# Ten sums of the first MLP products, and the order of the first two products, in a two-layer fp32 transformer trunk

## The chip, the cores and the metric

The kernel runs on one core of one Trainium2 chip. The metric is the device time of one execution in microseconds (us); of several runs the median is taken.

## The reference, cut to what matters

Both layers of the trunk end with the same kind of MLP on 1024 rows of 1024 values, in float32:

```python
def rms_norm(x, g):
    xf = x.astype(jnp.float32)
    y = xf * lax.rsqrt(jnp.mean(xf * xf, axis=-1, keepdims=True) + EPS)
    return (y * g.astype(jnp.float32)).astype(x.dtype)

def sq_relu_mlp(h, w_up, w_down):      # w_up 1024 x 4096, w_down 4096 x 1024
    u = jax.nn.relu(h @ w_up)
    return (u * u) @ w_down

for l in range(DEPTH):                 # DEPTH = 2
    ...                                # attention of layer l, its output through w_o, added to x
    x = x + sq_relu_mlp(rms_norm(x, mlp_norm_g[l]), mlp_w_up[l], mlp_w_down[l])
```

The change touches only the step from the attention's output projection into the first products with `w_up`, once per layer.

## The kernel before, in words

**Parts and precision.** A matmul here takes operands of a reduced float32 format. So each operand is split in two: ScalarE (ACT) copies it into that format (the high part, helper at L1075), VectorE (DVE) subtracts the copy from the original (the low part, L1609). A product is the sum of three matmuls, high by high, high by low and low by high (`three`, L2279; all are recorded under `mm`, L2277).

**Products.** The MLP's large matrix products are cut in blocks of two by two and done by a Winograd scheme with seven products per block pair, called A11, S1, S2, A12, S3, A22 and S4. The names beginning with S need sums: of the activations' quarters (tile `quad`, sums T1, T2, T4 and a difference that overwrites the quarter `h12`) and of the weights' quarters (`w_quad`; sums in `w_sum` or in place). Each product is four chunks (`kp` 0 to 3) of three matmuls over 512 columns, twelve in all. Chunk `kp` uses the activations' unit `kp`. Units 0 and 1 are ready long before; units 2 and 3 are made at the very end of the output projection, in seven slots each (one per product): ACT's `unit_hi` (L1355) and DVE's `unit_lo` (L1946).

**Order.** Each engine works through a list written out by hand, in order, and waits on counting semaphores. In the MLP a counter `k` runs over the products' places: 0 is A11 of block pair 0, then S1, S2, A12, S3 (place 4), A11 of pair 1 (5), A22 (6), S4 (7), S1 of pair 1 (8), S2 (9), A12 (10), S3 (11) and so on. At step `k` each engine does what `ops_at`, `act_ops_at` and a few `if` lines give it.

**The end of the output projection.** TensorE (PE) makes eight panels of x-sized output. DVE adds each to the old x (`add_x`, L1950, into `xs`), ACT scales it with the norm's gain into `quad` (`scaled`, L1368) and squares it (`squares`, L1374). GpSimd (POOL) adds the squares (`add_square`, L924, recorded at L927) and makes the sums of `quad` for all units (`minus`, recorded at L930), and the sums of the weights of pairs 0 and 1 (`sum_weights`, L937; adds at L944, differences at L930). The last panel comes in two halves, right half first.

**The first products.** PE does places 0 to 3, then `sum_squares` (L2565: sixteen matmuls of one column that add the squares over partitions), then place 4 and on; after place 7 `spread_factors` (L2572). Products share PSUM banks. S2 goes into the bank that A11 leaves, S3 into the same bank after S2. So PE waits, in `wait_bank` (L2596), before S2 for the first, before S3 for the second copy of that bank that ACT makes (`up_read`, L1409, counter `u_copied`). ACT does these copies in its own order: at its step 2 it splits the weights of S4 (`op_of_weights(7)`, which waits for the sum S4), at its step 3 it makes the second copy. The lines that matter:

```python
# ACT, in the loop over k
if at in (3, 5, 7):
    up_read(n, at // 2)
...
for place in act_ops_at(k):            # place k + 5
    op_of_weights(place)
# PE, wait_bank, kinds S2, S3, A22
pe.wait_ge(u_copied, 4 * NU * seg + 4 * n + {"S2": 1, "S3": 2, "A22": 3}[kind])
```

DVE splits in its own order: at its steps 0 to 3 the slots 3 to 6 of units 2 and 3 and one split of weights (`op_of_weights(k + 4)`) each. At the changes between slices of `w_down` DVE already makes the sums of weights itself (`sums_of_turn`, L2049); POOL leaves those out by `SECOND_OF_SLICE` (L167).

Of the kernel before, what the change touches and what calls it, by code (L numbers as in the profile page):

```python
# [163 lines left out]


LAST_OF_SLICE = tuple(NU + 4 * s - 1 for s in range(SLICES))
SECOND_OF_SLICE = tuple(NU + 4 * s + 1 for s in range(SLICES))  # L167


ACT_STEPS = (1, 2, 4, 4, 5, 6, 7, 7, 7, 7, 10, 10, 11, 12)  # L170
# [8 lines left out]
def trunk(nc, io):  # L179
    ctx = ExitStack()  # L180
    with ctx:
# [670 lines left out]
        def _(pool):  # L852
# [66 lines left out]
            def segment(seg):  # L919
                def clear():  # L920
                    for half in range(2):
                        pool.memset(ss[:, HALF * half:HALF * (half + 1)], 0.0).then_inc(ss_added, 1)

                def add_square(square, half, before):  # L924
                    pool.wait_ge(ss_added, before)
                    sh = ss[:, HALF * half:HALF * (half + 1)]
                    pool.tensor_tensor(sh, sh, square, ALU.add).then_inc(ss_added, 1)  # L927

                def minus(out, x, y):
                    return pool.tensor_tensor(out, x, y, ALU.subtract)  # L930

                if seg == 0:
                    pool.wait_ge(tr_ready, 144)
                else:
                    pool.wait_ge(ot_free, 32)
                clear()
                def sum_weights(n, part):  # L937

                    before = 4 * (NP * seg + n)
                    if part == 0:  # L940
                        pool.wait_ge(wq_in[n % 2], 32 * (NP // 2 * seg + n // 2 + 1))
                        if n:
                            pool.wait_ge(wop_split, products(seg, n - 1, "S2"))
                        pool.tensor_tensor(w_full(n, "S1"), quarter(n, 1, 0), quarter(n, 1, 1), ALU.add)\  # L944
                            .then_inc(wq_summed, 1)
                        pool.wait_ge(wq_summed, before + 1)
                        minus(w_full(n, "S3"), quarter(n, 0, 0), quarter(n, 1, 0)).then_inc(wq_summed, 1)
                        minus(w_full(n, "S2"), w_full(n, "S1"), quarter(n, 0, 0)).then_inc(wq_summed, 1)
                    else:
                        pool.wait_ge(wop_split, products(seg, n, "A12"))  # L950
                        pool.wait_ge(wq_summed, before + 3)
                        minus(w_full(n, "S4"), quarter(n, 0, 1), w_full(n, "S2")).then_inc(wq_summed, 1)

                def square_of(c, half):
                    return square_tile(half) if c == KC - 1 else quad[c // 2 % 2][:, (T2, T4)[half], :]

                for c in range(KC):
                    u, i = divmod(c, 2)
                    q = quad[u % 2]
                    h11, h12, h21, h22 = (q[:, TILE[t], :] for t in ((0, 0), (0, 1), (1, 0), (1, 1)))  # L960
                    if i == 0:

                        pool.wait_ge(h_ready, 16 * seg + 2 * c + 2)
                        minus(q[:, T1, :], h12, h11).then_inc(x_summed, 1)
                    if c < KC - 1:
                        for half in range(2):
                            pool.wait_ge(x_sq, 32 * seg + 2 * c + half + 1)
                            add_square(square_of(c, half), half, 36 * seg + 2 * c + half + 1)
                    if i:

                        pool.wait_ge(h_ready, 16 * seg + 2 * c + (1 if c == KC - 1 else 2))
                        pool.wait_ge(x_summed, 16 * seg + 4 * u + 1)
                        pool.wait_ge(ss_added, 36 * seg + 2 + 2 * (c + 1 if c < KC - 1 else c))
                        minus(q[:, T2, :], h22, q[:, T1, :]).then_inc(x_summed, 1)
                        minus(q[:, TILE[0, 1], :], h22, h12).then_inc(x_summed, 1)
                        if c == KC - 1:
                            pool.wait_ge(h_ready, 16 * seg + 2 * c + 2)
                        pool.wait_ge(x_summed, 16 * seg + 4 * u + 2)
                        minus(q[:, T4, :], h21, q[:, T2, :]).then_inc(x_summed, 1)
                    if c == KC - 3:  # L980
                        sum_weights(0, 0)
                for j, half in enumerate(halves_of(KC - 1)):
                    pool.wait_ge(x_sq, 32 * seg + 2 * KC - 2 + j + 1)
                    add_square(square_of(KC - 1, half), half, 36 * seg + 2 * KC)

                def last_squares(n):
                    for t in range(4):
                        m = 4 * (n - NP + 4) + t
                        pool.wait_ge(x_sq, 16 + m + 1)
                        add_square(square_tile(m), final(NP - 4 + m // 4, t)[1], 20 + m if m == 14 else 19 + m)  # L990

                for n in range(NP):
                    if n and n not in SECOND_OF_SLICE:
                        sum_weights(n, 0)
                    if n + 1 not in SECOND_OF_SLICE:
                        sum_weights(n, 1)
                    if seg == 0 and n > NP - 4:
                        if n == NP - 3:
                            clear()
                        last_squares(n - 1)  # L1000
                if seg == 0:
                    last_squares(NP - 1)
# [70 lines left out]
        def _(act):  # L1073
# [259 lines left out]
            def segment(seg):  # L1333
# [56 lines left out]
                for i in range(KC - 1):  # L1390
# [4 lines left out]
                    if i in (2, 4):  # L1395
                        for slot in range(7):
                            unit_hi(i // 2 - 1, slot)
                for k in range(5):
                    op_of_weights(k)
                scaled(KC - 1, (1,))  # L1400
                for slot in range(3):
                    for u in (2, 3):
                        unit_hi(u, slot)
                scaled(KC - 1, (0,))

                def x_bank(n):
                    return score[0][:, HALF * (n % 2):HALF * (n % 2 + 1)]
# [197 lines left out]
        def _(dve):  # L1605
# [327 lines left out]
            def segment(seg):  # L1933
# [16 lines left out]
                def add_x(i, halves=(0, 1)):  # L1950
                    u = i // 2
                    for half in halves:
# [4 lines left out]
                            dve.wait_ge(x_sq, 32 * seg + 2 * i + half - 1)  # L1957
                        add(xs[:, half, :], wo_bank[seg][i % 3][half], quad[u % 2][:, TILE[i % 2, half], :]).then_inc(xs_ready, 1)

                dve.wait_ge(o_split, seg * KC + EARLY[seg])  # L1960
                for c in range(EARLY[seg], KC):
                    dve.wait_ge(o_split_hi, seg * (KC - EARLY[0]) + c - EARLY[seg] + 1)
                    low(a_lo[:, c, :], oT[:, c, :], a_hi[:, c, :]).then_inc(o_split, 1)
                for i in range(KC - 1):
                    if i + 2 < KC and (seg or i):
                        split_panel(KC * seg + i + 2)
                    add_x(i)
                    if i in (2, 4):
                        for slot in range(7):
                            unit_lo(i // 2 - 1, slot)  # L1970
                for k in range(4):
                    op_of_weights(k)
                add_x(KC - 1, (1,))
                for slot in range(2):
                    for u in (2, 3):
                        unit_lo(u, slot)
                add_x(KC - 1, (0,))
                for u in (2, 3):
                    unit_lo(u, 2)

                def factors():

# [90 lines left out]
                for k in range(OPS + 6):  # L2073
# [20 lines left out]
                    if k < 4:  # L2094
                        for u in (2, 3):
                            unit_lo(u, 3 + k)
                    if 7 * NU <= k < OPS and k % 28 in (2, 3):
                        for part in ((0, 1) if k % 28 == 2 else (2,)):
                            sums_of_turn(k // 7 + 1, part)
                    for place in ops_at(k):  # L2100
# [174 lines left out]
        def _(pe):  # L2275
# [268 lines left out]
            def segment(seg):  # L2544
# [69 lines left out]
                    else:  # L2614
                        pe.wait_ge(y_added, y_count(seg, n, {"S2": "P1", "S3": "P6", "A22": "P7", "S4": "P5"}[kind]))

                for k in range(OPS):
                    n, kind = at_place(k)
                    slot = SLOTS.index(kind)
                    pe.wait_ge(wop_split, OPS * seg + k + 1)  # L2620
                    wait_bank(n, kind)
                    if n >= NU and n % 4 == 0:
                        pe.wait_ge(op_split, refill_splits(seg, (n - NU) // 4, 2 * slot + 1))
                    for kp in range(4):
                        if n == 0:
                            pe.wait_ge(op_split, unit_splits(seg, kp, slot))
                        cols = slice(P * kp, P * (kp + 1))
                        last = three(bank_of(n, kind), (w_part(kind, 0)[:, cols], w_part(kind, 1)[:, cols]),
                                     (x_part(slot, kp, 0), x_part(slot, kp, 1)),
                                     kp == 0 and kind in ("A11", "S1", "A12"),  # L2630
                                     kp == 3, skip_group_check=kind in ("S2", "S3", "A22", "S4"))
                    last.then_inc(prod, 1)
                    if k == 3:
                        sum_squares()
                    if k == 7:
# [268 lines left out]
```

## Time and profile before

| | us |
|---|---|
| median of three runs (2188.18 to 2189.26) | 2189.05 |
| time of the profiled execution | 2187.25 |
| its span, first to last instruction | 2184.8 |
| PE busy | 2138.0 (98%) |
| DVE busy | 1548.9 (71%) |
| ACT busy | 1139.0 (52%) |
| POOL (GpSimd) busy | 711.0 (33%) |

The profile is one execution. The profiled execution lies 2.45 us above its span and 1.8 us below the median. The chain of the work that ended last lies on PE for 77% of the span and on DVE for 7%. The two stretches that the change touches are those where the products with `w_up` begin: near 603 us in the first layer and near 1551 us in the second. A timeline row that stands for several instructions gives the length from the start of the first to the end of the last; the length of one instruction can reach past the start of the next, because engines overlap them. "Idle before" is given with what ended it.

### The profile page before, as it was taken

What the parts mean: (1) busy time and instruction counts of PE and PEld (TensorE: products, weight loads), DVE (VectorE), ACT (ScalarE), POOL (GpSimd) and SP (SyncE); (2) the same over time, 40 slices, a digit from 0 to 9 for tenths busy, and PEclk for the clock granted to TensorE, in tenths of its full rate; (3) what the DMA queues carried; (4) which work ended last, traced back from release to release, by engine and by line L of the source; (5) the groups of instructions that cost most, each with busy time, mean ns of one, the idle gap of its engine ahead of it and who ended that gap; (6) DMA issues with size and microseconds to landing.
All of it is one profiled execution on the core that took longest, in us unless ns stands there. A gap on an engine that the chain in (4) does not pass through costs nothing.

```text
span 2184.8 us, 34712 instructions
## 1 busy us (share of the span) xinstructions
PE 2138.0 (98%) x11580; PEld 1838.6 (84%) x11580; DVE 1548.9 (71%) x3023; ACT 1139.0 (52%) x2431; POOL 711.0 (33%) x1182
## 2 busy tenths in 40 slices
PE   7999999988999999999999999999999999999999
PEld 7899999977888888878888899988888888788887
DVE  6788788786586666777767757775766666876783
ACT  6566666655455455624434447664555555444342
POOL 4333433331642222132134225445622222112221
PEclk9999999999999999999999999999999999999999
DMA  7111110003424444744544111105244445754352
GB/s 220 30 30 30 30 29 23 1 21 111 130 87 159 159 155 139 280 174 168 184 139 159 63 53 49 30 11 174 92 159 159 150 139 209 260 193 147 104 188 82
DMA packets 191205, 257.72 MB, mean 118 GB/s; under 512 B 15168, under 2 KB 139584, under 8 KB 186432
## 3 DMA queue, kind: packets, MB, share of 16 engines
q1 hardware_dynamic: 191040, 255.65, 35.2%
q8 instruction: 87, 1.43, 0.3%
q14 instruction: 78, 0.64, 0.1%
HBM read 174.09 MB, written 79.69 MB: 116 GB/s over the span
## 4 chain that ended last, share of the span: by engine, by line
PE 77%; issue 9%; DVE 7%; POOLq 3%; ACT 1%; POOL 1%; DMA 1%; DVEq 0%; ACTq 0%; SPq 0%
PE score L2277 43%; PE trb L2277 15%; PE proj L2277 11%; PE pv L2277 5%; DVE xop L1609 2%; DVE xT L1935 1%; POOLq L536 1%; POOLq L538 1%; DVE w_op L1609 1%; POOL qk L905 1%; PE trb L2324 1%; DMA xop<-u_dram 1%; POOLq L534 1%; POOLq L530 1%; PE trb L2735 0%
## 5 line engine op out<-in xcount | busy, mean ns | idle before, releaser
L2277 PE MATMUL score<-xop,w_op 128*128 128x512 f32 x3840 | 889.1, 391 | 6.0 <-issue 3.3
L2277 PEld LDWEIGHTS score<-xop,w_op 128*128 128x128 f32 x3840 | 721.2, 188 | 159.2 <-issue 9.0
L2277 PE MATMUL trb<-xop,w_op 128*128 128x512 f32 x1536 | 361.9, 390 | 3.7 <-DVE xop L1609 3.7
L930 POOL TENSOR_TENSOR w_quad<-w_quad,w_sum 128x512 f32<-128x512 f32 x56 | 73.3, 1308 | 841.0 <-DVE w_op L1609 841.0
L2277 PEld LDWEIGHTS trb<-xop,w_op 128*128 128x128 f32 x1536 | 287.4, 188 | 67.0 <-issue 7.8
L1075 ACT ACTIVATE w_op<-w_quad 128x512 fp32r<-128x512 f32 (+1 forms) x336 | 212.6, 643 | 214.7 <-PE score L2277 93.2
L1609 DVE TENSOR_TENSOR w_op<-w_quad,w_op 128x512 fp32r<-128x512 f32 (+1 forms) x335 | 280.2, 840 | 41.3 <-ACT w_op L1075 41.3
L1935 DVE TENSOR_TENSOR xT<-score,xT 128x512 f32<-128x512 f32 x160 | 109.1, 686 | 145.1 <-PE score L2277 139.2
L1075 ACT ACTIVATE xop<-xop 128x1024 fp32r<-128x1024 f32 x112 | 117.2, 1054 | 61.6 <-DMA xop<-u_dram 61.3
L1075 ACT ACTIVATE quad<-score 128x512 f32<-128x512 f32 x96 | 57.3, 596 | 176.6 <-PE score L2277 174.2
L1180 ACT ACTIVATE p<-p,nm_a,slopes 128x128 f32<-128x128 f32 (+7 forms) x112 | 96.4, 863 | 90.2 <-DVE nm_a L1807 90.2
L2277 PE MATMUL proj<-wa_hi,a_hi 128*128 128x384 f32 x418 | 142.5, 341 | 0.0
L2277 PE MATMUL proj<-wa_hi,a_lo 128*128 128x384 f32 x418 | 139.9, 335 | 0.0
L2277 PE MATMUL proj<-wa_lo,a_hi 128*128 128x384 f32 x418 | 139.8, 334 | 0.0
L1609 DVE TENSOR_TENSOR xop<-xop 128x1024 fp32r<-128x1024 f32 x112 | 134.2, 1216 | 4.5 <-ACT xop L1075 4.5
L1075 ACT ACTIVATE w_op<-w_sum 128x512 fp32r<-128x512 f32 x128 | 77.1, 627 | 92.8 <-PE score L2277 30.3
L1935 DVE TENSOR_TENSOR quad<-trb,quad 128x512 f32<-128x512 f32 x64 | 44.1, 690 | 111.1 <-PE trb L2277 76.6
L2277 PE MATMUL score<-a_hi,w_op 128*128 128x512 f32 x368 | 110.3, 391 | 0.1
L1802 DVE CUSTOM_DVE_ANT_0 p<-score,dist_a 128x128 f32<-128x128 f32 (+7 forms) x112 | 80.2, 753 | 30.8 <-PE score L2277 30.6
L1938 DVE TENSOR_TENSOR quad<-quad 128x512 f32<-128x512 f32 x128 | 87.1, 701 | 9.2 <-issue 0.4
L1335 ACT ACTIVATE quad<-quad 128x512 f32<-128x512 f32 x96 | 60.1, 626 | 62.6 <-DVE quad L1935 62.6
L531 POOL TENSOR_TENSOR chain_p<-rstd_qk 128x8 f32<-128x8 f32 x96 | 19.1, 199 | 220.9 <-DVE rstd_qk L523 211.5
(331 smaller groups left out, 4298.7 us busy)
## 6 DMA issues: line engine op xcount, KB each, us to landing
xop<-u_dram SPq DMA_DIRECT2D x112, 512.0 KB, 5.4
u_dram<-quad SPq DMA_DIRECT2D x30, 1536.0 KB, 9.6
w_quad<-in_mlp_w_up SPq DMA_DIRECT2D x64, 512.0 KB, 5.5
w_quad<-in_mlp_w_down SPq DMA_DIRECT2D x64, 512.0 KB, 5.0
wa_raw<-in_a_w_qkv SPq DMA_DIRECT2D x96, 128.0 KB, 2.4
u_dram<-quad SPq DMA_DIRECT2D x34, 256.0 KB, 3.9
quad<-xT_dram SPq DMA_DIRECT2D x32, 256.0 KB, 3.7
xT_dram<-xs SPq DMA_DIRECT2D x32, 256.0 KB, 2.3
```

The source lines that it names most:

```text
L530: eng.drain()
L534: eng.drain()
L536: eng.drain()
L930: return pool.tensor_tensor(out, x, y, ALU.subtract)
L1075: return nc.scalar.activation(out, in_, ACT.Copy, scale=scale)
L1180: nc.scalar.activation(p[:, 0:keys], p[:, 0:keys], ACT.Exp, bias=nm_a[i][:, c:c + 1], scale=one(slopes, h), accum_out=ssum[par][:, c, s:s ...
L1335: return nc.scalar.activation(out, in_, ACT.Relu)
L1609: return nc.vector.tensor_tensor(out, full, hi.bitcast(F32), ALU.subtract)
L1802: nc.vector.tensor_tensor_reduce(out=p[:, 0:keys], in0=score[c][:, 0:keys], in1=dist_a[:, S - keys:S], scale=1.0, scalar=LOWEST, op0=ALU.a ...
L1935: return nc.vector.tensor_tensor(out, a, b, ALU.add)
L1938: return nc.vector.tensor_tensor(out, a, b, ALU.subtract)
L2277: return nc.tensor.matmul(out, a, b, start=start, stop=stop, **kw)
```

## The change

On POOL, the sums T2, `h12` and T4 of unit 3 (chunk 7), the three sums S1, S3, S2 of the weights of pair 0, and those of pair 1 with the S4 of pair 0 are left out. DVE does these ten per layer: pair 0's three (`first_sums`) ahead of the next to last `add_x`; the three of unit 3 (`last_sum`) between the slots 0 to 2 of the units; S4 of pair 0 and S1 of pair 1 at step 2, S3 and S2 of pair 1 at step 3 (`sums_of_turn`). The splits of weights of places 1 to 4 are moved between the slots on ACT, and those of 1 to 3 on DVE. PE does chunks 0 and 1 of A11 and of S1, then chunks 2 and 3 of A11 and of S1, and then place 2 and on as before. Nothing changes in the arithmetic, in the DMAs or in the SyncE queue's order.

```diff
-SECOND_OF_SLICE = tuple(NU + 4 * s + 1 for s in range(SLICES))
+SECOND_OF_SLICE = (1,) + tuple(NU + 4 * s + 1 for s in range(SLICES))
...
@@ POOL
-                    if i:
-
-                        pool.wait_ge(h_ready, 16 * seg + 2 * c + (1 if c == KC - 1 else 2))
+                    if i and c < KC - 1:
+
+                        pool.wait_ge(h_ready, 16 * seg + 2 * c + 2)
...
-                        if c == KC - 1:
-                            pool.wait_ge(h_ready, 16 * seg + 2 * c + 2)
...
-                    if c == KC - 3:
-                        sum_weights(0, 0)
...
@@ ACT
-                for k in range(5):
-                    op_of_weights(k)
+                op_of_weights(0)
+                op_of_weights(1)
                 scaled(KC - 1, (1,))
                 for slot in range(3):
                     for u in (2, 3):
                         unit_hi(u, slot)
+                    if slot == 0:
+                        op_of_weights(2)
+                    elif slot == 1:
+                        op_of_weights(3)
                 scaled(KC - 1, (0,))
+                op_of_weights(4)
...
@@ DVE
+                def last_sum(part):
+
+                    q = quad[1]
+                    h12, h21, h22 = (q[:, TILE[t], :] for t in ((0, 1), (1, 0), (1, 1)))
+                    if part == 0:
+                        dve.wait_ge(h_ready, 16 * seg + 15)
+                        dve.wait_ge(x_summed, 16 * seg + 13)
+                        dve.wait_ge(ss_added, 36 * seg + 16)
+                        minus(q[:, T2, :], h22, q[:, T1, :]).then_inc(x_summed, 1)
+                    elif part == 1:
+                        minus(h12, h22, h12).then_inc(x_summed, 1)
+                    else:
+                        dve.wait_ge(h_ready, 16 * seg + 16)
+                        dve.wait_ge(x_summed, 16 * seg + 14)
+                        minus(q[:, T4, :], h21, q[:, T2, :]).then_inc(x_summed, 1)
+
+                def first_sums():
+
+                    before = 4 * NP * seg
+                    dve.wait_ge(wq_in[0], 32 * (NP // 2 * seg + 1))
+                    add(w_full(0, "S1"), quarter(0, 1, 0), quarter(0, 1, 1)).then_inc(wq_summed, 1)
+                    minus(w_full(0, "S3"), quarter(0, 0, 0), quarter(0, 1, 0)).then_inc(wq_summed, 1)
+                    dve.wait_ge(wq_summed, before + 1)
+                    minus(w_full(0, "S2"), w_full(0, "S1"), quarter(0, 0, 0)).then_inc(wq_summed, 1)
...
                 for i in range(KC - 1):
+                    if i == KC - 2:
+                        first_sums()
...
-                for k in range(4):
-                    op_of_weights(k)
+                op_of_weights(0)
                 add_x(KC - 1, (1,))
-                for slot in range(2):
+                for slot in range(3):
+                    if slot < 2:
+                        op_of_weights(slot + 1)
+                    else:
+                        add_x(KC - 1, (0,))
                     for u in (2, 3):
                         unit_lo(u, slot)
-                add_x(KC - 1, (0,))
-                for u in (2, 3):
-                    unit_lo(u, 2)
+                    last_sum(slot)
+                op_of_weights(3)
...
-                    if 7 * NU <= k < OPS and k % 28 in (2, 3):
+                    if (k < 7 or 7 * NU <= k < OPS) and k % 28 in (2, 3):
                         for part in ((0, 1) if k % 28 == 2 else (2,)):
                             sums_of_turn(k // 7 + 1, part)
                     for place in ops_at(k):
                         op_of_weights(place)
...
@@ PE
-                for k in range(OPS):
+                def product_parts(k, parts):
...
+                for first in (0, 1):
+                    product_parts(first, (0, 1))
+                for k in range(OPS):
+                    product_parts(k, (2, 3) if k < 2 else range(4))
```

## Rows read from the trace of the kernel before

**Rows 1.** The page, part 1: busy us (share of the span) and instructions

```profile
PE 2138.0 (98%) x11580; PEld 1838.6 (84%) x11580; DVE 1548.9 (71%) x3023; ACT 1139.0 (52%) x2431; POOL 711.0 (33%) x1182
```

**Rows 2.** Timeline of PE, 575 to 640 us: start, us, line, operation, count, idle before

```profile
603.16 2.94 PE L2277 MATMUL score<-xop,w_op 128*128 128x512 f32 x12
...
608.68 5.60 PE L2277 MATMUL score<-xop,w_op 128*128 128x512 f32 x24
614.12 1.84 PE L2277 MATMUL proj<-ones,ss 128*128 128x1 f32 x16
616.18 10.01 PE L2277 MATMUL score<-xop,w_op 128*128 128x512 f32 x36 [0.22 <-issue]
626.03 2.88 PE L2277 MATMUL trb<-xop,w_op 128*128 128x512 f32 x12
```

**Rows 3.** Timeline of PE, 1525 to 1590 us (second MLP)

```profile
1562.39 1.84 PE L2277 MATMUL proj<-ones,ss 128*128 128x1 f32 x16
1564.48 10.05 PE L2277 MATMUL score<-xop,w_op 128*128 128x512 f32 x36 [0.25 <-issue]
1574.37 2.88 PE L2277 MATMUL trb<-xop,w_op 128*128 128x512 f32 x12
```

**Rows 4.** Timeline of ACT, 580 to 632 us

```profile
607.55 0.58 ACT L1075 ACTIVATE quad<-score 128x512 f32<-128x512 f32 x1
608.02 1.14 ACT L1075 ACTIVATE xop<-quad 128x512 fp32r<-128x512 f32 x2
...
614.97 0.63 ACT L1075 ACTIVATE w_op<-w_quad 128x512 fp32r<-128x512 f32 x1 [1.63 <-POOL w_quad L930]
615.50 0.58 ACT L1075 ACTIVATE quad<-score 128x512 f32<-128x512 f32 x1
```

**Rows 5.** Timeline of ACT, 1490 to 1582 us (second MLP)

```profile
1563.27 0.63 ACT L1075 ACTIVATE w_op<-w_quad 128x512 fp32r<-128x512 f32 x1 [1.64 <-POOL w_quad L930]
1563.80 0.58 ACT L1075 ACTIVATE quad<-score 128x512 f32<-128x512 f32 x1
```

**Rows 6.** Timeline of POOL (GpSimd), 560 to 632 us

```profile
609.76 3.48 POOL L927 TENSOR_TENSOR ss<-ss,st 128x512 f32<-128x512 f32 x2 [0.52 <-ACT st L1338]
613.21 1.72 POOL L930 TENSOR_TENSOR w_quad<-w_quad,w_sum 128x512 f32<-128x512 f32 x1
```

**Rows 7.** Timeline of DVE (VectorE), 580 to 632 us

```profile
591.80 1.37 DVE L1935 TENSOR_TENSOR xs<-score,quad 128x512 f32<-128x512 f32 x2 [9.40 <-PE score L2277]
...
608.67 1.72 DVE L1609 TENSOR_TENSOR xop<-quad,xop 128x512 fp32r<-128x512 f32 x2 [0.59 <-ACT xop L1075]
610.32 1.78 DVE L1609 TENSOR_TENSOR w_op<-w_quad,w_op 128x512 fp32r<-128x512 f32 x1
612.02 3.46 DVE L1609 TENSOR_TENSOR xop<-quad,xop 128x512 fp32r<-128x512 f32 x2
...
621.06 1.28 DVE L1609 TENSOR_TENSOR xop<-quad,xop 128x512 fp32r<-128x512 f32 x2
622.26 0.68 DVE L1609 TENSOR_TENSOR w_op<-w_quad,w_op 128x512 fp32r<-128x512 f32 x1
```

**Rows 8.** Windows of 2 us: busy (x) of PE, PEld, DVE, ACT, POOL; PEclk; DMA share, GB/s

```profile
616.00:618.00 2.00, 1.82 (x5) 1.46 (x6) 2.00 (x2) 1.64 (x4) 1.92 (x2) 0.60 0.00 0
618.00:620.00 2.00, 2.00 (x7) 1.58 (x6) 2.00 (x2) 0.00 (x0) 1.98 (x2) 0.55 0.00 0
...
1564.00:1566.00 2.00, 1.75 (x8) 1.42 (x8) 2.00 (x2) 1.94 (x4) 1.92 (x2) 0.83 0.04 8
...
1568.00:1570.00 2.00, 2.00 (x8) 1.59 (x8) 2.00 (x4) 0.63 (x1) 0.28 (x1) 0.82 0.00 0
```

**Rows 9.** Windows of 2 us in the attention stage, PE alone: busy (x), PEclk, DMA

```profile
478.00:480.00 2.00, 2.00 (x10) 0.50 0.00 0
480.00:482.00 2.00, 1.28 (x6) 0.50 0.00 0
482.00:484.00 2.00, 2.00 (x13) 0.50 0.01 4
```

More of the change, by code:

```diff
@@ L968, in segment @@
                             add_square(square_of(c, half), half, 36 * seg + 2 * c + half + 1)
-                    if i:
-                        pool.wait_ge(h_ready, 16 * seg + 2 * c + (1 if c == KC - 1 else 2))
+                    if i and c < KC - 1:
+                        pool.wait_ge(h_ready, 16 * seg + 2 * c + 2)
                         pool.wait_ge(x_summed, 16 * seg + 4 * u + 1)
-                        pool.wait_ge(ss_added, 36 * seg + 2 + 2 * (c + 1 if c < KC - 1 else c))
+                        pool.wait_ge(ss_added, 36 * seg + 2 + 2 * (c + 1))
                         minus(q[:, T2, :], h22, q[:, T1, :]).then_inc(x_summed, 1)
                         minus(q[:, TILE[0, 1], :], h22, h12).then_inc(x_summed, 1)
-                        if c == KC - 1:
-                            pool.wait_ge(h_ready, 16 * seg + 2 * c + 2)
                         pool.wait_ge(x_summed, 16 * seg + 4 * u + 2)
                         minus(q[:, T4, :], h21, q[:, T2, :]).then_inc(x_summed, 1)
-                    if c == KC - 3:
-                        sum_weights(0, 0)
                 for j, half in enumerate(halves_of(KC - 1)):
@@ L2615, in wait_bank @@
                         pe.wait_ge(y_added, y_count(seg, n, {"S2": "P1", "S3": "P6", "A22": "P7", "S4": "P5"}[kind]))
-                for k in range(OPS):
+                def product_parts(k, parts):
                     n, kind = at_place(k)
                     slot = SLOTS.index(kind)
[L2620 to L2624, printed above, removed]
+                    if parts[0] == 0:
+                        pe.wait_ge(wop_split, OPS * seg + k + 1)
+                        wait_bank(n, kind)
+                        if n >= NU and n % 4 == 0:
+                            pe.wait_ge(op_split, refill_splits(seg, (n - NU) // 4, 2 * slot + 1))
+                    for kp in parts:
                         if n == 0:
@@ L2631, in segment @@
                                      kp == 3, skip_group_check=kind in ("S2", "S3", "A22", "S4"))
-                    last.then_inc(prod, 1)
+                    if parts[-1] == 3:
+                        last.then_inc(prod, 1)
+                for first in (0, 1):
+                    product_parts(first, (0, 1))
+                for k in range(OPS):
+                    product_parts(k, (2, 3) if k < 2 else range(4))
                     if k == 3:
```

## The prediction

> **What bounds the kernel now.** I read the page's first part first: PE is busy for 98% of the span [rows 1], so time is won only where PE stands or runs slowly, and lost only where another engine makes PE stand. Then the timeline of PE where the first products begin. Twenty-four matmuls take 608.68 to 614.12, 0.2267 us each; at that pace the forty-eight of the first four places, from 603.16 to 614.12, would need 10.88 us, and they take 10.96 [rows 2]. So the first products lose 0.08 us to waits. Two losses follow. The one-column matmuls of `sum_squares` are over at 614.12 + 1.84 = 615.96, and place 4 (S3) starts at 616.18. And the 36 matmuls from there take 9.85 us to 626.03 where 36 x 0.2267 = 8.16 would do: 1.69 us too many [rows 2]. The windows say why: TensorE's granted clock is 0.60 and 0.55 in 616 to 620, that is, the lower of its two levels (1.2 GHz) for about 1.6 + 1.8 = 3.4 us; PE did the one-column matmuls just before [rows 8]. The second layer repeats it: S3 at 1564.48 after an end at 1564.23, and 36 matmuls in 9.89 us [rows 3, 8].
>
> What releases S3 is seen on ACT. The second copy of the bank runs 615.50 to 616.08, and PE starts 0.10 us later; in the second layer the copy ends at 1564.38, and PE starts 0.10 us later again [rows 2 to 5]. ACT itself had waited 1.63 us for GpSimd's sum S4, which ended at 613.21 + 1.72 = 614.93 [rows 4, 6]: ACT splits S4's weights at 614.97 and only then makes the copy. So the chain from the sum S4 to PE is 0.04 + 0.53 + 0.68 = 1.25 us, and it already ends last here, by 0.2 us. The change moves the sum S4 to another place.
>
> **The change, part by part.** Times are of the first layer; the second has the same pattern 948.3 us later.
>
> *Prices on VectorE.* Splits and sums alike have two SBUF inputs of 128x512. Alone they start 0.60 us apart (621.06 to 622.26 for two); beside a running GpSimd operation they start 1.70 us apart (610.32, 612.02), because both engines are slowed [rows 6, 7].
>
> *A rule set against this row.* The Trainium skill ("VectorE: DVE Perf Modes", section "The DRAIN you can't avoid") says that the next operation does not start until the pipe is empty. The row doesn't bear that out: each operation is listed with 0.68 us, and the next starts after 0.60 [rows 7]. By the rule the nine operations counted below would take 0.7 us more, and the sum would be 1.4 us higher.
>
> *Pair 0's three sums (`first_sums`).* DVE idles 9.40 us before 591.80 [rows 7]. Even at 1.78 each beside GpSimd they take 5.3. Cost nothing; were the idle time gone, the next `add_x` would be late by 1.8 to 5.3.
>
> *Unit 3's three sums and the new order of splits.* Three times 0.60 on DVE, between slots 0 to 2. GpSimd no longer runs there, which gives back at least as much, and the half panel's `add_x` no longer stands behind three splits. Nothing late: place 3's split is needed when S2 ends, 12 x 0.2267 after 608.68, and at 0.60 each it ends near 607.7.
>
> *Two products' first parts ahead.* Chunks 2 and 3 of A11 are asked for 1.36 us later (six matmuls). At most the 0.08 us of waits goes. A11 ends 1.36 us later, near 607.4, so the first copy, at 607.55 before [rows 4], starts some 0.1 us later, and what stands behind it on ACT with it. S2 at 608.6 still finds it done.
>
> *S4 of pair 0 (`sums_of_turn`, step 2): the term that decides.* On DVE it stands behind slots 3, 4 and 5 of two units each and the splits of places 4 and 5: eight operations, it is the ninth. The first started at 608.67 after ACT's 608.02 [rows 4, 7]; with the copy 0.1 later, 608.78. Two of the nine meet GpSimd's two additions of squares, which stay (609.76 to 613.24) [rows 6]: 2 x 1.70 + 7 x 0.60 = 7.6, plus 0.08 to the end of the last: 616.46. Plus the chain of 1.25: S3 starts at 617.7 instead of 616.18. **PE stands 1.5 us longer per layer, 3.0 in all**; it was ready at 615.96. Queued behind the wait on ACT are the copy, slot 6 and the splits of places 8 and 9, which have time. Bounds: if neither addition met a split, 2.2 less, S4 at 614.3 and no wait, a gain of 0.2 per layer; if a third operation were slowed, 1.1 more. I take the middle: the rows show exactly two slowed operations beside these two additions.
>
> *S1, S3, S2 of pair 1.* S1 takes 0.60 ahead of the split of place 6, which ends near 617.7 and is needed two products after S3, 5.4 us later. S3 and S2 precede the split of place 7, which ends near 621; it ended at 622.94 before [rows 7]. The load that waits for that split goes out 1.8 us earlier and delays nothing that the rows show. GpSimd's ten operations of 1.3 to 1.7 us were on PE's path only through S4.
>
> *The clock.* PE now stands during the slow stretch. If that lies where it did, from about 616.4 to 619.8 and from 1565.3 to 1568.7 [rows 8], PE waits 1.3 and 0.7 us of it, time that would have passed at half pace anyway: 1.0 us comes back. But does the clock then rise? In the attention stage it stays at 0.50 through 478 to 484 although PE is only short of work at times (1.28 of 2 us busy in 480 to 482) [rows 9]; in the products it rose after a stretch in which PE never stood [rows 2, 8]. In the changed kernel PE stands in the slow stretch. A second slow stretch costs 1.69 like the first. Bounds 0 and 3.4 for two layers; I take 3.4, since the rows of the attention stage, with gaps of the same size, are nearest.
>
> **Sum**: 3.0 - 0.2 (waits of the first products) - 1.0 + 3.4 = 5.2 us. Against the profiled execution that is 2187.25 + 5.2; it lies 1.8 below the median of the runs, so I add the difference to the median: 2189.05 + 5.2 = **2194.3 us**.
>
> **The rivals.** *The clock rises where it did* (or is low only once): the same wait without a second slow stretch, +1.8, or with one in one layer, +3.5: 2190.8 to 2192.6, not distinguishable from no change. For it: the wait lies partly ahead of the slow stretch in the second layer, where only 0.7 us of standing falls into it. Against: rows 9. Chance 0.33.
>
> *DVE is in time.* The place where this decides is the sum S4: if it ends before about 614.7, ACT's copy is done when `sum_squares` is, and PE wins the 0.2 per layer and the 0.1 of the first products: 2188.5. For it: GpSimd is quiet from 613 on, so seven of DVE's nine operations take a third of what they did. Against: S4 is the ninth in line, and 5.4 us of bare work from 608.78 end at 614.3 only if GpSimd's additions don't interfere. If moreover the shift kept the clock up after the one-column matmuls, 2 x 1.69 more would be won, 2185.1, still under the bound. Chance 0.10.
>
> *DVE is later than counted*: a third operation beside the additions, 1.1 per layer: 2196.5. Chance 0.10.
>
> The change doing other than it says I leave out: every sum removed from GpSimd has its one place on DVE in the diff.
>
> **How the numbers follow.** The forecast has 0.47, the rivals 0.33, 0.10 and 0.10. A measurement of this kernel can tell 0.2% (4.4 us, 2184.7 to 2193.4) from no change. Forecast and later DVE lie above: 0.57. The clock rival and most of DVE in time lie within: 0.38. That leaves 0.05 for faster, for a stall of PE in other executions that this trace doesn't show. Of the range, the low end takes in the clock rival whole, down to 2188.9 near DVE in time; the high end, 2196.5, takes in the later DVE. The forecast's own range is 2193.4 to 2195.5.
>
> **What would show it.** In the changed profile: an idle time of PE of about 1.7 us right after the one-column matmuls in both layers, released by ACT's copy of the bank; ahead of it ACT idle some 3 us until DVE's sum into `w_quad`, which ends near 616.5; DVE's operations at 0.60 from 613 on; the granted clock at half for 6 to 7 us after 616 rather than 3.4. S3 starting at 616 would make the prediction wrong; so would slots 3 to 5 done by 613.5, or a clock back at full by 620, which would leave +1.8.

## The result and the profile after

The changed kernel takes 2194.22 us (median of 21 runs, 2188.22 to 2196.30), the kernel before 2189.91 us beside it (21 runs, 2188.14 to 2191.70). The ratio is 1.0017, 95% interval 1.0011 to 1.0023: slower by about 0.2%. The ratio is worked out over all runs and is not the quotient of the two medians, which lie 4.31 us apart. The profiled execution took 2196.21 us with a span of 2193.4. It lies 8.96 us above the one of before; what the change itself did to it is read stage by stage below.

The page, part 1, answers to [rows 1]: PE is busy for longer, POOL for less, and the sums are now on DVE.

```profile
PE 2142.7 (98%) x11580; PEld 1842.9 (84%) x11580; DVE 1553.9 (71%) x3043; ACT 1138.6 (52%) x2431; POOL 680.8 (31%) x1162
```

Timeline of PE in both MLPs, after (start, length, line, operation, count, idle before); it answers to [rows 2, 3].

```profile
605.52 1.52 PE L2307 MATMUL score<-xop,w_op 128*128 128x512 f32 x6
...
610.96 5.60 PE L2307 MATMUL score<-xop,w_op 128*128 128x512 f32 x24
616.40 1.84 PE L2307 MATMUL proj<-ones,ss 128*128 128x1 f32 x16
619.91 11.31 PE L2307 MATMUL score<-xop,w_op 128*128 128x512 f32 x36 [1.68 <-DVE w_op L1610]
...
1568.65 1.84 PE L2307 MATMUL proj<-ones,ss 128*128 128x1 f32 x16
1572.16 11.31 PE L2307 MATMUL score<-xop,w_op 128*128 128x512 f32 x36 [1.68 <-DVE w_op L1610]
```

The first 48 matmuls take 10.88 us (10.96 before), then PE stands 1.68 us ahead of S3 in either layer (0.22 and 0.25 before). The row names a split on DVE as what ended the wait; the timelines of ACT and DVE show another. That of ACT, after, in both MLPs answers to [rows 4, 5]:

```profile
618.70 0.63 ACT L1071 ACTIVATE w_op<-w_quad 128x512 fp32r<-128x512 f32 x1 [3.10 <-DVE w_quad L1939]
619.24 0.58 ACT L1071 ACTIVATE quad<-score 128x512 f32<-128x512 f32 x1
...
1570.95 0.63 ACT L1071 ACTIVATE w_op<-w_quad 128x512 fp32r<-128x512 f32 x1 [3.10 <-DVE w_quad L1939]
1571.48 0.58 ACT L1071 ACTIVATE quad<-score 128x512 f32<-128x512 f32 x1
```

The timeline of DVE, after, in the first MLP answers to [rows 7]:

```profile
610.95 1.29 DVE L1610 TENSOR_TENSOR xop<-quad,xop 128x512 fp32r<-128x512 f32 x2 [0.88 <-ACT xop L1071]
612.16 1.79 DVE L1610 TENSOR_TENSOR w_op<-w_quad,w_op 128x512 fp32r<-128x512 f32 x1
613.87 2.39 DVE L1610 TENSOR_TENSOR xop<-quad,xop 128x512 fp32r<-128x512 f32 x2
616.19 0.68 DVE L1610 TENSOR_TENSOR w_op<-w_quad,w_op 128x512 fp32r<-128x512 f32 x1
616.79 1.28 DVE L1610 TENSOR_TENSOR xop<-quad,xop 128x512 fp32r<-128x512 f32 x2
617.99 0.68 DVE L1939 TENSOR_TENSOR w_quad<-w_quad,w_sum 128x512 f32<-128x512 f32 x1
618.60 0.68 DVE L1936 TENSOR_TENSOR w_sum<-w_quad 128x512 f32<-128x512 f32 x1
619.20 0.68 DVE L1610 TENSOR_TENSOR w_op<-w_quad,w_op 128x512 fp32r<-128x512 f32 x1
```

The sum S4 is the row at 617.99 with `w_quad` written at L1939. It ends at 618.67; ACT, idle for 3.10 us, splits it at 618.70 and makes the second copy of the bank from 619.24 to 619.82; PE starts at 619.91, 0.09 us later. The split that PE's row names is the one at 619.20, by its place in DVE's order that of place 6 (A22); S3 needs that of place 4, which ended at 612.16 + 1.79 = 613.95. So the wait is the chain S4, split, copy, S3.

The windows of after, in the first MLP, answer to [rows 8] (busy us and count of PE, PEld, DVE, ACT, POOL; then PEclk, DMA share, GB/s).

```profile
616.00:618.00 2.00, 2.00 (x19) 1.92 (x17) 2.00 (x5) 0.00 (x0) 0.00 (x0) 1.00 0.00 0
618.00:620.00 2.00, 0.33 (x4) 0.27 (x3) 1.87 (x4) 1.30 (x3) 0.00 (x0) 0.80 0.00 0
620.00:622.00 2.00, 2.00 (x5) 1.61 (x6) 1.63 (x3) 1.37 (x3) 0.00 (x0) 0.50 0.00 0
622.00:624.00 2.00, 2.00 (x6) 1.52 (x6) 2.00 (x5) 0.63 (x1) 0.00 (x0) 0.50 0.00 0
624.00:626.00 2.00, 2.00 (x6) 1.54 (x5) 1.27 (x3) 0.59 (x2) 0.00 (x0) 0.50 0.53 98
626.00:628.00 2.00, 2.00 (x10) 1.63 (x9) 1.54 (x4) 1.04 (x3) 0.15 (x1) 1.00 1.03 357
```

The clock is at its lower level for 0.8 us of the second window and all of the next three, 6.8 us instead of 3.4. It falls at 619.2, while PE stands.

All later comparisons use times counted from the start of A11, so that what happened earlier doesn't enter. Place 9 begins 108 matmuls of 512 columns, the one-column block and `spread_factors` after A11. The two layers agree within 0.04 us except where two values stand.

| kernel | S3 starts | A22 starts | 36 matmuls from S3 | place 9 starts | median us, ratio [95%] |
|---|---|---|---|---|---|
| before | 13.02 | 20.15, 20.19 | 9.85, 9.88 | 30.24 | |
| after | 14.40 | 22.82 | 11.14 | 32.86 | 2194.22, 1.0017 [1.0011, 1.0023] |
| e3_order_alone | 13.03 | 20.21, 20.15 | 9.90, 9.86 | 30.26 | 2189.49, 1.0002 [0.9993, 1.0011] |
| e1_copy_ahead | 12.58 | 18.17 | 8.33 | 28.13 | 2184.32, 0.9978 [0.9969, 0.9987] |
| e10_sum_s4_earlier | 12.58 | 18.17 | 8.32 | 28.12 | 2185.14, 0.9979 [0.997, 0.9988] |
| e5_filler | 14.39 | 19.93 | 8.26 | 29.87 | 2189.57, 0.9998 [0.9989, 1.0007] |
| e4_copy_ahead_before | 12.64 | 19.41 | 9.69 | 30.27 | 2188.74, 0.9997 [0.9988, 1.0006] |
| e2_four_sums_back | 12.58 | 18.90 | 9.24 | 29.79 | 2190.01, 0.9999 [0.999, 1.0008] |

Ratios are to the kernel before, run beside each (medians 2189.24 to 2189.91). e8_copy_ahead_again and e9_copy_ahead_old_order lie within 0.03 us of e1_copy_ahead in every column of times, and e6_ones_spread and e7_ones_spread_before have another order of matmuls; they are told in the text.

### The profile page after: what moved, and what is told of

It reads as the page before. It is cut to its first block, busy times and chain, and to the rows that moved or that the text cites. A ratio compares the mean times of both kernels' runs of the same rounds, so it can differ in the third digit from the quotient of the medians.

```text
span 2193.4 us, 34708 instructions
## 1 busy us (share of the span) xinstructions
PE 2142.7 (98%) x11580; PEld 1842.9 (84%) x11580; DVE 1553.9 (71%) x3043; ACT 1138.6 (52%) x2431; POOL 680.8 (31%) x1162
## 4 chain that ended last, share of the span: by engine, by line
PE 76%; issue 9%; DVE 8%; POOLq 3%; ACT 1%; POOL 1%; DMA 1%; DVEq 0%; ACTq 0%; SPq 0%
PE score L2307 42%; PE trb L2307 14%; PE proj L2307 11%; PE pv L2307 5%; DVE xop L1610 2%; DVE w_op L1610 1%; DVE xT L1936 1%; POOLq L536 1%; POOLq L538 1%; PE trb L2354 1%; POOL qk L905 1%; DMA xop<-u_dram 1%; POOLq L534 1%; POOLq L530 1%; PE trb L2772 1%
## 5 line engine op out<-in xcount | busy, mean ns | idle before, releaser
L1939 DVE TENSOR_TENSOR quad<-quad 128x512 f32<-128x512 f32 x134 | 91.1, 700 | 9.2 <-issue 0.4
```

The source lines that it names most:

```text
L1939: return nc.vector.tensor_tensor(out, a, b, ALU.subtract)
```

## The experiments

The theory: the loss is the wait of S3 for the chain behind the sum S4, and a longer half clock that this standing brings. Rivals: TensorE's new order, a later wait of DVE, or a half clock that comes at this place whatever PE does.

**TensorE's order alone**, on the kernel before.

```diff
-                for k in range(OPS):
+                for first in (0, 1):
+                    product_parts(first, (0, 1))
+                for k in range(OPS):
+                    product_parts(k, (2, 3) if k < 2 else range(4))
```

> The kernel before with PE's new order of the first two products alone. Theory: the 0.08 us of waits in the first products go at most, the first copy comes 0.1 us later or not at all, S3 as before: ratio 1.000 within 0.0003. Rival B (the order costs, by switching banks or by holding back the first copy): S2 stands or the first 24 matmuls take over 5.6 us, ratio over 1.0005.

The order wins 0.08 us in the first 48 matmuls, but S3 starts no earlier (13.03 against 13.02 us). It has no share in the loss.

**ACT's copy ahead of the split of S4's weights**, in the changed kernel.

```diff
 def act_ops_at(k):
-    if 0 <= step < 7 * NU and step % 28 in (2, 3):
-        return () if step % 28 == 2 else (place - 1, place)
+    if (k < 7 or 0 <= step < 7 * NU) and k % 28 in (2, 3):
+        return () if k % 28 == 2 else (place - 1, place)
```

> The changed kernel, but ACT makes the second copy of the bank (and slot 6) ahead of the split of S4's weights. Theory (the sum S4 on VectorE is late, and only because ACT's copy stands behind its split does PE wait): S3 starts within 0.3 us of the end of the one-column matmuls in both layers, the 1.7 us of standing are gone, the half clock lasts 3.4 us at most per layer instead of 6.8, and the time is that of the kernel before less 0.2 to 0.8 us: ratio 0.9997. Rival A (VectorE itself bounds: the splits of slots 4 and 5 and of place 4 are late too): PE still stands over 1 us before or in S3, ratio 1.001 or more. Rival B (the loss comes from the new order of the products or from the other seven sums): the ratio stays at 1.0017.

Timeline of ACT in e1_copy_ahead:

```profile
614.42 0.60 ACT L1071 ACTIVATE quad<-score 128x512 f32<-128x512 f32 x1 [0.15 <-DVE xop L1610]
614.92 1.14 ACT L1071 ACTIVATE xop<-quad 128x512 fp32r<-128x512 f32 x2
617.37 0.64 ACT L1071 ACTIVATE w_op<-w_quad 128x512 fp32r<-128x512 f32 x1 [1.31 <-DVE w_quad L1939]
```

Timeline of PE in e1_copy_ahead:

```profile
615.07 1.84 PE L2307 MATMUL proj<-ones,ss 128*128 128x1 f32 x16
616.77 8.49 PE L2307 MATMUL score<-xop,w_op 128*128 128x512 f32 x36
```

The copy is over at 615.02, and S3 follows the block of one-column matmuls without a wait. There is no half clock behind it either, and 36 matmuls take 8.33 us where 36 x 0.2267 = 8.16 is the bare pace. From A11 to place 9 it is 4.73 us less than in the changed kernel, in each layer, and 2.11 less than in the kernel before. **This version beats both kernels**, by more than was expected. The same kernel once more, on another chip:

> The kernel of e1_copy_ahead once more, on this chip, beside e5_filler and e6_ones_spread. 2184.3 us again (ratio to before 0.997 to 0.9985) if its gain is its own; 2187 to 2189 if the first reading was luck of the clock.

2185.30 us, 0.9981 [0.9972, 0.9991]: the gain is its own. Its windows behind S3, which starts at 616.34, show the clock at full (columns as above):

```profile
616.00:618.00 2.00, 2.00 (x12) 1.73 (x12) 2.00 (x4) 1.06 (x2) 0.00 (x0) 1.00 0.00 0
618.00:620.00 2.00, 2.00 (x10) 1.63 (x10) 2.00 (x5) 0.18 (x1) 0.00 (x0) 1.00 0.00 0
```

**The sum S4 earlier on DVE**, ACT's order untouched: the other end of the same chain.

```diff
+                    if k == 1:
+                        sums_of_turn(1, 0)
                     if (k < 7 or 7 * NU <= k < OPS) and k % 28 in (2, 3):
-                        for part in ((0, 1) if k % 28 == 2 else (2,)):
+                        for part in ((1,) if k == 2 else (0, 1) if k % 28 == 2 else (2,)):
```

> The changed kernel, ScalarE's order untouched, but VectorE makes the sum S4 of pair 0 one step earlier, at step 1 behind slot 4, ahead of three operations (the split of place 5 and slot 5 of both units). Theory (the wait ahead of S3 is S4's place on VectorE and then the chain sum, split, copy): the sum ends 1.80 us earlier, near 616.85 where it ended 618.67, ScalarE's copy near 618.0, and S3 follows the one-column products with a gap of at most 0.3 us; no half clock; time 2184.5 to 2186.5 us, as with the copy ahead. Rival (the copy waits for something else too, or the gap stays over 0.35 us): S3 still late, half clock behind it, 2189 to 2193 us. Second rival (what VectorE does later for it, the split of place 5 and slot 5, is asked for sooner): TensorE waits ahead of place 5 or 6, 2186 to 2189 us.

Timeline of DVE in e10_sum_s4_earlier, the sum alone:

```profile
617.52 0.68 DVE L1939 TENSOR_TENSOR w_quad<-w_quad,w_sum 128x512 f32<-128x512 f32 x1
```

Timeline of ACT, the same kernel:

```profile
618.24 0.63 ACT L1071 ACTIVATE w_op<-w_quad 128x512 fp32r<-128x512 f32 x1 [1.29 <-DVE w_quad L1939]
618.77 0.58 ACT L1071 ACTIVATE quad<-score 128x512 f32<-128x512 f32 x1
```

Timeline of PE, the same kernel:

```profile
617.75 1.84 PE L2309 MATMUL proj<-ones,ss 128*128 128x1 f32 x16
619.45 6.90 PE L2309 MATMUL score<-xop,w_op 128*128 128x512 f32 x29
```

The copy ends at 619.35, S3 starts at 619.45, just when the block is over. Three operations earlier on DVE do what the other order on ACT does, so the chain is shown from both of its ends.

**The wait kept, the standing filled.** Seven more matmuls into a bank that nobody reads, behind the one-column block of the changed kernel; their result is used nowhere.

```diff
                     last.then_inc(ss_sum, 1)
+                    for _ in range(7):
+                        mm(pv[:, :], x_part(0, 0, 0)[:, 0:P], x_part(0, 1, 0), True, True)
```

> The changed kernel with seven more products of 512 columns into a bank that nobody reads, right behind the one-column products, in each layer (output unchanged), so that TensorE works in the 1.68 us in which it stood there. It takes the two parts of the loss asunder: the wait itself stays (S3 starts no earlier, A11 to S3 about 14.4 us), the standing goes. Theory (the half clock follows the standing): no stretch at half clock behind S3 in either layer, the 36 products from S3 take 8.3 to 8.6 us instead of 11.15, and from A11 to the 108th product it is about 29.9 us (the 28.13 of e1_copy_ahead and the 1.8 that S3 is later) instead of 32.86; time 2188 to 2189.5 us, so the half clock costs the change about as much as the wait. Rival (the half clock comes from the one-column products or from the layer's start, whatever stands behind): half clock as before, 2194 us. Second rival (a later wait of VectorE was hidden under the half clock here too, as in the kernel before): clock full, but TensorE waits ahead of A22, time 2190 to 2192.

Timeline of PE in e5_filler:

```profile
616.41 1.84 PE L2307 MATMUL proj<-ones,ss 128*128 128x1 f32 x16
618.11 1.88 PE L2307 MATMUL pv<-xop 128*128 128x512 f32 x7
619.92 8.42 PE L2307 MATMUL score<-xop,w_op 128*128 128x512 f32 x36
```

Windows of e5_filler, columns as above:

```profile
618.00:620.00 2.00, 2.00 (x11) 1.44 (x11) 1.87 (x4) 1.30 (x3) 0.00 (x0) 1.00 0.00 0
620.00:622.00 2.00, 2.00 (x9) 1.66 (x10) 1.63 (x3) 1.38 (x3) 0.00 (x0) 1.00 0.00 0
```

S3 starts as late as in the changed kernel, 14.39 us from A11, but the clock stays up and the 36 matmuls take 8.26 us instead of 11.14. So useless work there is worth 2.99 us per layer. The two parts of the loss are apart: against e1_copy_ahead, the wait is 29.87 - 28.13 = 1.74 us, the half clock 32.86 - 29.87 = 2.99 us. The median, 2189.57, came out 0.07 us above what was expected.

**The copy ahead on the kernel before**, the same edit of `act_ops_at`, and **four of the ten sums back on GpSimd** in the changed kernel (S4 of pair 0 and S1, S3, S2 of pair 1), where the copy waits for GpSimd as before.

> The kernel before with ACT's second copy ahead of the split of S4's weights, nothing else. Theory (the same chain already ended last before the change, by 0.2 us): S3 follows the one-column matmuls 0.2 us sooner per layer, 0.4 us in all, hardly to be told from no change by times (ratio 0.9998), but seen in the timeline of PE. Rival (PE's start after the one-column matmuls is its own issue time): the gap of 0.47 us from the last one-column matmul to S3 stays.

```diff
-SECOND_OF_SLICE = (1,) + tuple(NU + 4 * s + 1 for s in range(SLICES))
+SECOND_OF_SLICE = tuple(NU + 4 * s + 1 for s in range(SLICES))
...
-                    if (k < 7 or 7 * NU <= k < OPS) and k % 28 in (2, 3):
+                    if 7 * NU <= k < OPS and k % 28 in (2, 3):
```

> The changed kernel, but the sum S4 of pair 0 and the three sums of pair 1 are GpSimd's again; the other six stay on VectorE and PE keeps the new order. Theory: GpSimd's S4 ends some 11.8 us after A11's start as before, S3 starts 0.2 to 0.3 us after the one-column matmuls, half clock 3.4 us at most; ratio 1.000 within 0.0004. Rival B (the other six sums or PE's order cost): ratio stays at 1.0017.

Timeline of PE in e4_copy_ahead_before:

```profile
617.15 5.75 PE L2277 MATMUL score<-xop,w_op 128*128 128x512 f32 x24
623.93 3.00 PE L2277 MATMUL score<-xop,w_op 128*128 128x512 f32 x12 [1.03 <-issue]
```

Timeline of DVE, the same kernel:

```profile
618.46 3.47 DVE L1609 TENSOR_TENSOR xop<-quad,xop 128x512 fp32r<-128x512 f32 x2
621.86 0.68 DVE L1609 TENSOR_TENSOR w_op<-w_quad,w_op 128x512 fp32r<-128x512 f32 x1
622.46 1.28 DVE L1609 TENSOR_TENSOR xop<-quad,xop 128x512 fp32r<-128x512 f32 x2
```

Timeline of ACT, the same kernel:

```profile
623.23 0.60 ACT L1075 ACTIVATE quad<-score 128x512 f32<-128x512 f32 x1 [1.18 <-DVE xop L1609]
```

Timeline of PE in e2_four_sums_back, from A22 on:

```profile
623.20 3.01 PE L2307 MATMUL score<-xop,w_op 128*128 128x512 f32 x12 [0.57 <-issue]
```

For comparison slot 6 on DVE in e1_copy_ahead, where A11 starts at 604.19:

```profile
618.47 1.28 DVE L1610 TENSOR_TENSOR xop<-quad,xop 128x512 fp32r<-128x512 f32 x2
```

In e4_copy_ahead_before S3 starts 0.38 us earlier than before and the half clock is gone, which was not expected, yet place 9 starts at 30.27 us as before: PE now stands 1.03 us ahead of A22 and 0.38 us ahead of `spread_factors`. The rows give the chain. A22 starts 0.10 us after ACT's third copy of the bank, and that copy overwrites a tile which DVE's slot 6 reads first (622.46 to 623.14). Slot 6 is late because DVE goes at 1.7 us an operation beside GpSimd's sums. In e2_four_sums_back S3 follows the block at once, since GpSimd's S4 ends 11.28 us from A11 there (11.77 before), and the loss is gone (0.9999): the other six sums and the new order don't bring it. It has the same later waits, 0.57 us ahead of A22 and 0.39 us ahead of `spread_factors`. So the kernel before had a second wait of DVE under its half clock, and the ten sums take it away: e1_copy_ahead against e4_copy_ahead_before is 2.14 us less per layer.

**The one-column matmuls spread** over the places 4 and 5, one call (two recorded matmuls) after each chunk, together with the copy ahead, on the changed kernel and on the one before.

```diff
-                    if k == 3:
-                        sum_squares()
...
+                        if k in (4, 5):
+                            sum_squares(4 * (k - 4) + kp)
```

> The changed kernel with ScalarE's copy ahead (as e1_copy_ahead), and the sixteen one-column products no longer in one block behind S1 of pair 1 but one after each part of the next two products, S3 and S2. VectorE reads their sums at 624.5 us in e1_copy_ahead, and they would be there by about 622. Theory (with the copy ahead TensorE waits for nothing here and is the bound; the clock is already full): nothing is won but what the one-column products cost less between long ones than in a block, 0 to 1.5 us per layer of the 1.70 us that the block takes; 2181.5 to 2184.5 us. Rival (the block of one-column products itself lowers the clock later, or a wait of S3 for its operands is covered by it): a wait of 0.5 to 1.5 us ahead of S3 or A22 shows and the time is 2184.5 to 2187.

> The same two edits on the kernel before (GpSimd still makes the five sums of layer's start that the change moves). Theory (there VectorE, at 1.7 us an operation beside GpSimd, sets when A22 can start, about 624 us): whatever TensorE saves ahead of A22 it waits there, so the gap ahead of A22 grows from 1.4 us and the time stays at e4_copy_ahead_before's, 2188 to 2189.5 us. Rival (VectorE's sums are not the bound): 2 to 3 us less than e4_copy_ahead_before, 2185.5 to 2187 us.

Places 4 and 5 are S3 and A11 of pair 1, and the block that is spread stood behind place 3 (A12); the first expectation names them otherwise. The second says five sums on GpSimd, and it is all ten. Neither won: 2184.93 us, 0.9978 [0.9969, 0.9987], the same as e1_copy_ahead, and 2190.83 us, 1.0001 [0.9992, 1.001]. Both medians lie above what the theories named (2181.5 to 2184.5 and 2188 to 2189.5). From A11 to place 9 e6_ones_spread needs 28.30 us (28.13 in a block), so between long matmuls the sixteen cost no less. e7_ones_spread_before shows what the clock does when PE stands behind long matmuls. Timeline of PE in it:

```profile
611.01 5.60 PE L2277 MATMUL score<-xop,w_op 128*128 128x512 f32 x24
616.94 0.93 PE L2277 MATMUL score<-xop,w_op 128*128 128x512 f32 x3 [0.33 <-issue]
```

Windows of the same kernel, columns as above:

```profile
616.00:618.00 2.00, 1.67 (x9) 1.15 (x8) 2.00 (x3) 1.76 (x4) 2.00 (x2) 1.00 0.00 0
618.00:620.00 2.00, 2.00 (x12) 1.70 (x12) 2.00 (x2) 1.03 (x2) 1.92 (x2) 1.00 0.00 0
```

PE stands 0.33 us ahead of S3 and the clock stays up. Then PE waits 0.50 us ahead of A22 and 0.39 us ahead of `spread_factors`. The gap ahead of A22 did not grow, since PE came to it later, but A22 starts at 19.40 us from A11 as in e4_copy_ahead_before (19.41; 19.68 in the second layer), so DVE still is the bound, as the theory had it.

**TensorE's old order** in e1_copy_ahead.

```diff
-                for first in (0, 1):
-                    product_parts(first, (0, 1))
                 for k in range(OPS):
-                    product_parts(k, (2, 3) if k < 2 else range(4))
+                    product_parts(k, range(4))
```

> The kernel of e1_copy_ahead with TensorE's old order: A11 whole, then S1 whole, instead of chunks 0 and 1 of both first. Theory (the order alone was worth 0.08 us a layer on the kernel before, in e3_order_alone; and with the ten sums on VectorE the slots of units 2 and 3 for A11 and S1 end at 604.7 us in e8_copy_ahead_again where the old order asks for the third chunk of A11 at 606.5 and of S1 at 609.2): no wait of TensorE ahead of those chunks, 0 to 0.2 us more per layer, time within 0.5 us of e1_copy_ahead's 2184.3 to 2185.3. Rival (the ten sums on VectorE delay the slots, and the order pays for that): idle time of over 0.5 us ahead of the third chunk of A11 in each layer, time 2186 to 2189 us.

2185.33 us, 0.9982 [0.9973, 0.9991], and 28.10 us from A11 to place 9: with the sums on DVE the new order does nothing, for or against. The times that the expectation gives for the third chunks are not those of the old order: counted from A11 at 603.76 us in e8_copy_ahead_again they would be asked for at 605.1 and 607.8 us. The slots for them end at 602.3 (A11) and 604.7 us (S1), in time as well.

## Why the prediction was right, step by step

- **The wait.** Predicted: the chain from S4 ends 1.5 us per layer later. Measured from the end of the first 48 matmuls to S3: 13.02 - 10.96 = 2.06 us before, 14.40 - 10.88 = 3.52 after, 1.46 more. S4 is the ninth operation as counted; from 610.95 to 618.67 it took 7.72 us, predicted 7.68. Just two of the operations were slowed by GpSimd's additions (612.16, and the first at 613.87). That it was no more is in part luck: [rows 7] has a third one slowed in the kernel before, since the two at 608.67 take 1.72 us where two alone take 1.28, and the prediction read exactly two there.
- **The rule set against the row.** The Trainium skill ("VectorE: DVE Perf Modes", "The DRAIN you can't avoid") by its first rule would have put S4 0.7 us later. The same section adds that a next operation that is not held back starts earlier. The trace agrees with the addition: 0.60 us from start to start at 0.68 us of length, in the changed kernel too (618.60 to 619.20).
- **The first products.** Predicted at most 0.1 us won per layer; it was 0.08. The order alone brings it (e3_order_alone), and so do the ten sums with the old order: in e9_copy_ahead_old_order the first 48 matmuls take 10.88 us too. The first copy on ACT came 0.11 us earlier, counted from A11, and not 0.1 later (4.28 us, 4.39 before).
- **The clock.** Predicted 3.4 - 1.0 = 2.4 us for two layers. The 36 matmuls took 11.14 instead of 9.85 and 9.88 us: 2.55. The half clock lasted 6.8 us, as forecast. e5_filler shows the cause: without the standing there is none. That holds for the first stretch too, which the prediction took as given wherever PE stands: it is gone in e4_copy_ahead_before as well. The prediction's reason for the second stretch, the likeness to the attention stage, was tested by no run.
- **The sum.** From A11 to place 9 each layer takes 2.6 us more, 5.2 for both, the predicted sum. The profiled execution lost 3.7 us more elsewhere: its A11 began 2.36 us later, and 1.33 us more passed from the first MLP's place 9 to the second's A11, in code that no edit reaches. Of the 2.36 us, 2.2 were there at 511 us, ahead of the first edited line, with a stretch at half clock at 15.0 us that the profile of before doesn't have; of the 1.33, about 1.1 came near 1460 us, where there is another such stretch. A11's start differs from 603.16 to 606.87 us among the twelve profiles without regard to the edits. The ratio of the runs, 0.17%, is 3.7 us, and the medians differ by 4.31 us, both less than 5.2. So that 2194.22 us came within 0.1 of the 2194.3 forecast is partly luck: the loss was smaller, and the kernel before took 0.86 us more beside it (2189.91) than the 2189.05 that the prediction started from. The runs' mean granted clock went from 0.991 to 0.997, and the two fastest, 2188.22 and 2188.36 us, had 0.996 and 0.997. As an estimate, with the rounding of these figures, that leaves them at most 2 x 0.0045 x 2186 = 19.7 and 2 x 0.0035 x 2186 = 15.3 us at half clock in all, while the twelve profiles have 17.5 us or more outside the two places. If the rest of these two executions was like the profiles, at most some 2 us of the profiled 13.7 can have lain behind S3. No trace of such an execution was taken, and why it should be so stays open.
- **The rivals.** The clock that rises where it did is out. DVE in time did not happen, but e10_sum_s4_earlier made it happen, and gave 2185.14 us. The 2185.1 named for it, with the clock kept up, was right in its parts: 2.12 us per layer less from A11 to place 9, where 3.95 us for two layers were named. The closeness of the medians is luck in part, with the kernel before at 2189.86 beside it.
- **What was wrong.** "GpSimd's ten operations of 1.3 to 1.7 us were on PE's path only through S4" is not so. They also held back slot 6, on which A22 depends: it starts 17.94 us from A11 in e4_copy_ahead_before (622.46) and 14.28 in e1_copy_ahead (618.47), and A22 starts at 19.41 and 18.17, 1.2 us apart. It cost nothing in the sum because the half clock covered it before and DVE was faster after, but it is what the ten sums are worth: the expectation for e1_copy_ahead missed this, and it came out 4 to 5 us below the kernel before.

## What to carry to other kernels

Moving work to a faster engine can lose where the moved operation stands late in that engine's list and a third engine, in order, holds a release of PE behind it: here it was a copy that waited behind a split it doesn't need. Before a wait is costed at nothing, ask whether it is hidden by a slow stretch that the edit removes; and after a regression, try the order of the waiting engine before undoing the move. Here one edit of ACT's order turned +0.17% into -0.2%.

## What the hardware showed unexpectedly

In the profiled executions the half clock came at this place only where PE stood right behind a block of one-column matmuls. It followed in all six layers where PE stood there, 0.22 us or more by the profile (before, e3_order_alone, after). It did not in the fourteen where long matmuls followed the block at once, useful (e1_copy_ahead, e8_copy_ahead_again, e9_copy_ahead_old_order, e10_sum_s4_earlier, e2_four_sums_back, e4_copy_ahead_before) or useless (e5_filler). It did not either when PE stood behind long matmuls, 0.33 us in e7_ones_spread_before and 1.03 us in e4_copy_ahead_before. So in the kernel before a standing of 0.22 us brought 3.4 us at half pace, and in the changed kernel one of 1.68 us brought 6.8. Why the second is longer no run separates, and by the clocks of the two fastest runs the half clock need not come in every execution. Elsewhere the clock can be low without such a block, as in the attention stage [rows 9].
